# Reordering two helper engines' work: the sums of the first seven-product chunk, and the weights of the last down parts

**Profiler page.** One profiled execution on the slowest core, in us unless ns is written; L12 is line 12 of the kernel. 1 busy time (PEld: TensorE's weight loads), 2 busy tenths in 40 slices (PEclk: granted clock), 3 DMA queues, 4 the chain that ended last, 5 costly groups with the idle time before them and its releaser, 6 DMA issues.

```text
span 2258.3 us, 32421 instructions
## 1 busy us (share of the span) xinstructions
PE 2218.6 (98%) x13130; PEld 1917.2 (85%) x13130; DVE 1629.9 (72%) x2428; ACT 1139.5 (50%) x1843; POOL 0.2 (0%) x4
## 2 busy tenths in 40 slices
PE   9999899999999999999999999999999999899999
PEld 7777899999778899998889878998977767798997
DVE  5655878787676969697777785776765777676774
ACT  5755543444465534354535563543555885543542
POOL 0000000000000000000000000000000000000000
PEclk9999999999999999999999999999999999999999
DMA  4222232232222232232311222322232112222323
GB/s 150 77 84 75 79 108 94 103 112 69 95 92 89 78 112 94 103 111 68 126 60 63 88 80 95 112 94 103 83 120 75 57 57 77 91 94 98 108 85 102
DMA packets 37301, 206.94 MB, mean 92 GB/s; under 512 B 4257, under 2 KB 4769, under 8 KB 17825
## 3 DMA queue, kind: packets, MB, share of 16 engines
q1 hardware_dynamic: 34560, 199.17, 25.2%
q10 hardware_dynamic: 2592, 5.70, 0.8%
HBM read 202.76 MB, written 2.10 MB: 91 GB/s over the span
## 4 chain that ended last, share of the span: by engine, by line
PE 90%; DVE 5%; ACT 3%; issue 1%; DMA 0%; SPq 0%; ACTq 0%; DVEq 0%
PE ps L959 30%; PE ps L346 17%; PE ps L348 17%; PE ps L347 17%; PE ps L1463 2%; DVE low_w L415 1%; PE ps L2663 1%; ACT high_w L394 1%; PE ps L1518 1%; PE ps L1487 1%; PE ps L2194 1%; PE ps L1513 1%; PE ps L2682 1%; PE ps L1479 1%; DVE form_lows_t L656 0%
## 5 line engine op out<-in xcount | busy, mean ns | idle before, releaser
L415 DVE TENSOR_TENSOR low_w<-raw_w,high_w 128x2048 fp32r<-128x2048 f32 (+4 forms) x211 | 420.5, 1994 | 109.8 <-ACT high_w L394 108.6
L394 ACT ACTIVATE high_w<-raw_w 128x2048 fp32r<-128x2048 f32 (+4 forms) x211 | 351.6, 1668 | 137.0 <-DMA raw_w<-in_w_m_dn 90.0
L346 PE MATMUL ps<-ffn_hidh,high_w 128*128 128x512 f32 x864 | 337.8, 391 | 1.0 <-DVE low_w L415 0.4
L347 PE MATMUL ps<-ffn_hidl,high_w 128*128 128x512 f32 x864 | 336.5, 389 | 0.0
L348 PE MATMUL ps<-ffn_hidh,low_w 128*128 128x512 f32 x864 | 336.2, 389 | 0.0
L959 PE MATMUL ps<-forms_th,forms_s 128*128 128x256 f32 x816 | 232.7, 285 | 21.7 <-ACT forms_kept L1005 13.4
L959 PE MATMUL ps<-xh,high_w 128*128 128x256 f32 x816 | 233.4, 286 | 1.2 <-DVE low_w L415 1.2
L959 PE MATMUL ps<-xl,high_w 128*128 128x256 f32 x816 | 232.8, 285 | 0.0
L959 PE MATMUL ps<-xh,low_w 128*128 128x256 f32 x816 | 232.7, 285 | 0.0
L959 PE MATMUL ps<-forms_th,form_lows_s 128*128 128x256 f32 x816 | 232.0, 284 | 0.0
L959 PE MATMUL ps<-form_lows_t,forms_s 128*128 128x256 f32 x816 | 231.9, 284 | 0.0
(11 more groups left out here) (347 smaller groups left out, 4561.5 us busy)
## 6 DMA issues: line engine op xcount, KB each, us to landing
raw_w<-in_w_f_gu SPq DMA_DIRECT2D x44, 1024.0 KB, 4.8
raw_w<-in_w_m_up SPq DMA_DIRECT2D x32, 1024.0 KB, 4.8
raw_w<-in_w_m_dn SPq DMA_DIRECT2D x24, 1024.0 KB, 4.8
raw_w<-in_w_f_dn SPq DMA_DIRECT2D x8, 1024.0 KB, 4.8
raw_w<-in_w_m_dn SPq DMA_DIRECT2D x16, 512.0 KB, 3.4
raw_w<-in_w_b_qk SPq DMA_DIRECT2D x8, 1024.0 KB, 4.8
raw_w<-in_w_f_dn SPq DMA_DIRECT2D x8, 896.0 KB, 4.5
raw_w<-in_w_f_dn SPq DMA_DIRECT2D x16, 448.0 KB, 3.3
```

The costliest lines, as they stand in the source:

```text
L346: pe.matmul(out, sh, mh, start=start, stop=False)
L347: pe.matmul(out, sh, ml, start=False, stop=False)
L394: act.activation(wh[slot][:, 0:elems], raw[slot][:, 0:elems], ACT.Copy).then_inc(w_rounded, 1)
L415: dve.tensor_tensor(wl[slot][:, 0:elems], raw[slot][:, 0:elems], wh[slot][:, 0:elems].bitcast(F32), ALU.subtract).then_inc(w_split, 1)
```

**Timings so far.**

- time, median of 3 runs: 2255.88 us (2255.43 to 2257.61)
- profiled execution: time, span: 2260.14 us, 2258.3 us
- PE busy: 2218.6 us (98%)
- DVE busy: 1629.9 us (72%)
- ACT busy: 1139.5 us (50%)
- chain that ended last: PE 90%, DVE 5%, ACT 3%, issue 1%
- granted TensorE clock, mean: 0.994

**Computes.**

```python
def _swiglu(h, w_gate_up, w_down):
    gu = h @ w_gate_up
    gate, up = gu[..., :D_FF], gu[..., D_FF:]
    return (jax.nn.silu(gate) * up) @ w_down
def sqrelu_mlp(xn, w1, w2):
    return jnp.square(jax.nn.relu(xn @ w1)) @ w2
# first stack, per layer
    h = h + mix
    h = h + _swiglu(_rmsnorm(h, ffn_norm[layer]), f_w_gate_up[layer], f_w_down[layer])
# second stack, per layer (the mixer is gla_mixer, then diff_mixer)
    h = h + mixer(...)
    h = h + sqrelu_mlp(rms_norm(h, mlp_norm[layer]), mlp_w1[layer], mlp_w2[layer])
```

**Change tried.** In the mixer's output projection with forms, the sums of the first seven-product chunk's weights, their rounding and their remainder move from the up stage into the end of the Resid stage, between the steps of the last forms. The steps of the forms are reordered with them, and the next weights' rounding goes ahead of the rounding of the summed squares. In the down parts that end a block (a fold without forms), the weights two chunks ahead are rounded and split before the new residual is rounded and its remainder taken, save in the last chunk. No operation is added or removed.

```diff
-    prepared = {"act": 0, "dve": 0, "sum": 0, "low": 0}
+    prepared = {"act": 0, "dve": 0, "sum": 0, "high": 0, "low": 0}
...
-    def round_weights(act, upto):
-
-        for c in range(prepared["act"], min(upto + 1, len(CHUNKS))):
-            elems, slot = CHUNKS[c][1], c % NS
-            act.wait_ge(w_loaded[slot], 16 * (c // NS + 1))
+    def round_sums(act, upto):
+
+        for c in range(prepared["high"], min(upto + 1, len(CHUNKS))):
+            prepared["high"] = c + 1
             if c in FORM_OF:
                 f = FORM_OF[c]
                 act.wait_ge(Z["summed"], 3 * f + 2)
                 act.activation(s_hi[f % 2][:, :, :], s_raw[f % 2][:, :, :], ACT.Copy).then_inc(Z["rounded"], 1)
-                act.wait_ge(Z["summed"], 3 * f + 3)
+
+    def round_weights(act, upto):
+
+        for c in range(prepared["act"], min(upto + 1, len(CHUNKS))):
+            elems, slot = CHUNKS[c][1], c % NS
+            act.wait_ge(w_loaded[slot], 16 * (c // NS + 1))
+            round_sums(act, c)
+            if c in FORM_OF:
+                act.wait_ge(Z["summed"], 3 * FORM_OF[c] + 3)
             act.activation(wh[slot][:, 0:elems], raw[slot][:, 0:elems], ACT.Copy).then_inc(w_rounded, 1)
             prepared["act"] = c + 1
...
-    def forms_high(act, F, n):
-
-        s = F.s
+    def forms_gain(act, F, n):
+
         if n:
-            wait_for(act, s["formed"], 5 * n)
+            wait_for(act, F.s["formed"], 5 * n)
         for t in range(2):
             act.activation(xf[:, t, :], h[:, 2 * n + t, :], ACT.Copy, scale=F.weight(2 * n + t))\
-               .then_inc(s["formed"].sem, 1)
-        wait_for(act, s["formed"], 5 * n + 5)
+               .then_inc(F.s["formed"].sem, 1)
+
+    def forms_high(act, F, n):
+        wait_for(act, F.s["formed"], 5 * n + 5)
         act.activation(th[:, n, :, :], traw[:, n, :, :], ACT.Copy).then_inc(F.s["fhigh"].sem, 1)
...
     def resid_act(act, R):
 
+        F, end = R.fold, R.st.count - 1
+        forms = F and F.forms
+
         def one(c, n):
-            if R.fold:
-                fold_act(act, R.fold, n)
-                if n == R.st.count - 1 and not R.fold.inner:
-                    sums_high(act, R.fold)
+            if not forms and n < end:
+                round_weights(act, c + 2)
+            if F:
+                fold_act(act, F, n)
             round_weights(act, c + 2)
+            if F and n == end and not F.inner:
+                sums_high(act, F)
             if n and forms:
-                forms_high(act, R.fold, n - 1)
-
-        forms = R.fold and R.fold.forms
+                forms_gain(act, F, n - 1)
+                forms_high(act, F, n - 1)
+
         if forms:
             round_weights(act, R.st.base + 2)
         each_chunk(R.st, one)
         if forms:
-            forms_high(act, R.fold, R.st.count - 1)
+            forms_gain(act, F, end)
+            round_sums(act, R.st.base + end + 1 + PLAIN)
+            forms_high(act, F, end)
...
             dve.tensor_tensor(to, to, made, ALU.add).then_inc(R.added.sem, 1)
-            if R.fold:
-                fold_dve(dve, R.fold, n)
-                if n == R.st.count - 1 and not R.fold.inner:
-                    sums_low(dve, R.fold)
-            sum_weights(dve, c + 2)
+            if not F:
+                return
+            if not forms and n < end:
+                split_weights(dve, c + 2)
+            if forms and n > 1:
+                forms_low(dve, F, n - 2)
+            fold_dve(dve, F, n)
             split_weights(dve, c + 2)
+            if n == end and not F.inner:
+                sums_low(dve, F)
             if n and forms:
-                if n > 1:
-                    forms_low(dve, R.fold, n - 2)
-                forms_dve(dve, R.fold, n - 1)
-
-        forms = R.fold and R.fold.forms
+                forms_dve(dve, F, n - 1)
+
         split_weights(dve, R.st.base + (2 if forms else 1))
         each_chunk(R.st, one)
         if forms:
-            forms_low(dve, R.fold, R.st.count - 2)
-            forms_dve(dve, R.fold, R.st.count - 1)
-            forms_low(dve, R.fold, R.st.count - 1)
+            sum_weights(dve, R.st.base + end + 1 + PLAIN)
+            forms_low(dve, F, end - 1)
+            forms_dve(dve, F, end)
+            split_sums(dve, R.st.base + end + 1 + PLAIN)
+            forms_low(dve, F, end)
```

More of the change, by code:

```diff
@@ L382, in sum_weights @@
             dve.tensor_tensor(w[:, A21, :], to[:, S2, :], w[:, A12, :], ALU.add).then_inc(Z["summed"], 1)
+    def round_sums(act, upto):
+        for c in range(prepared["high"], min(upto + 1, len(CHUNKS))):
+            prepared["high"] = c + 1
+            if c in FORM_OF:
+                f = FORM_OF[c]
+                act.wait_ge(Z["summed"], 3 * f + 2)
+                act.activation(s_hi[f % 2][:, :, :], s_raw[f % 2][:, :, :], ACT.Copy).then_inc(Z["rounded"], 1)
     def round_weights(act, upto):
@@ L388, in round_weights @@
             act.wait_ge(w_loaded[slot], 16 * (c // NS + 1))
+            round_sums(act, c)
             if c in FORM_OF:
-                f = FORM_OF[c]
-                act.wait_ge(Z["summed"], 3 * f + 2)
-                act.activation(s_hi[f % 2][:, :, :], s_raw[f % 2][:, :, :], ACT.Copy).then_inc(Z["rounded"], 1)
-                act.wait_ge(Z["summed"], 3 * f + 3)
+                act.wait_ge(Z["summed"], 3 * FORM_OF[c] + 3)
             act.activation(wh[slot][:, 0:elems], raw[slot][:, 0:elems], ACT.Copy).then_inc(w_rounded, 1)
@@ L860, in resid_act @@
         if forms:
-            forms_high(act, R.fold, R.st.count - 1)
+            forms_gain(act, F, end)
+            round_sums(act, R.st.base + end + 1 + PLAIN)
+            forms_high(act, F, end)
     def resid_dve(dve, R):
+        F, end = R.fold, R.st.count - 1
+        forms = F and F.forms
         def one(c, n):
             par = R.pair(c)
-            if not R.fold:
+            if not F:
                 split_weights(dve, c + 1)
```

**Effect.** The edit saved 1.3% of the run time.

The changed kernel takes 2227.19 us (2226.88 to 2227.96, 4 runs), the kernel before 2256.14 us over its 4 runs beside it: 28.9 us less, ratio 0.9871 with a 95% interval of 0.9854 to 0.9888. The forecast was 2237.0 us with a range down to 2230.5 us.

The account below looks back on a forecast made before the run. PE, busy nearly all the time, bounds the kernel; its idle time can be won. 16.4 us in the blocks plus 3.3 in the down parts, less one: 2255.9 - 18.9 = 2237.0 us, range 2230.5 to 2245.0.

Parts of the forecast that it names:

- waits twice at each first seven-product chunk: At four chunks, PE waits for the sums' remainder and then the first product's PSUM copy: 8.3 + 13.4 = 21.7 us.
- was to keep about 2 us in each block: At the first copy out of PSUM, a wait of about 2 us stays because PE also arrives sooner.
- The copy 4.1 us sooner in each block: First seven-product chunks: weight remainder, next chunk's sums and copy come 4.1 us sooner per block, 16.4 us in all.
- the forms end about where they did: With durations laid out in the new order, the forms' end hardly moves; the sums' remainder is ready some 5 us sooner.
- the sums moved into the gaps: First block: sums fill DVE's idle 1.13 and 1.12 us during the forms' rounding; ACT had idled another 1.97 us.
- The down parts at 3.3 us: Last down parts: next stage's weights rounded and split over 2 us sooner, taking 3.3 of 4.6 us of PE waits.
- the 1 us set aside for shifts absorbed: Whole kernel: one us given back from the summed gain of 19.7 us for shifts that later stages absorb.
- The way to slower: Early weights delay input tiles in three last down parts, forms' remainders delay plain chunks: 1.2 us per step, 2268 us; slower 0.01.

**Why the forecast had the direction right and the size wrong.**

The main cause of the 28.9 us (2227.19 us for 2256.14) is that DVE and ACT reach the first copy out of PSUM in each of the four MLP blocks 4.9 us sooner, 19.6 us in all, for TensorE had stood waiting for it. With the forms and sums reordered alone the kernel took 2233.7 us, about 23 us less than before. The reordered down parts alone took it to 2249.3 us, 7.5 us less.

- **That TensorE bounds the kernel and waits twice at each first seven-product chunk: right.** The wait for the sums' remainder (8.3 us in four) vanished. The wait for the copy was to keep about 2 us in each block, and kept 1.7 to 2.4. But the forecast took its 16.4 us out of the 21.7 us of these two waits, which leaves 1.3 us a block, not 2. The two rows gave back 13.6 us while the copies came 19.6 us sooner: they aren't all of the path. It also holds 1.2 us of waits for the chunk's own weights' remainder, which are gone, and in blocks 2 and 3 a stretch at half clock ahead of the copy, which had shortened the wait for it.
- **The copy 4.1 us sooner in each block, 16.4 us in all: too small.** It comes 4.9 us sooner (27.78 us after the last add for 32.68, the same difference in all four blocks), 19.6 us. The step that failed is "the forms end about where they did": with the sums put between them they still end 17.9 us after the add instead of 18.8, and the sums' remainder is ready 7.5 us sooner, not 5.
- **That the sums moved into the gaps make the gain in the blocks: about half of it.** With the sums put back where they were, and the rest of the new order kept, the kernel took 2240.4 us. So, with the new order of the forms in place, moving them is worth 13.2 us, and 2.25 of the 4.9 us of each block. The other 2.65 us come from the order of the forms' steps, which was run as one. By the rows of the first block, about 2.1 us of it is that the next weights are rounded while DVE sums the squares (ACT had idled 1.49 us there), and about 0.5 us that the forms' remainder no longer stands between a rounding and the next forms.
- **The down parts at 3.3 us: too small by half.** They are worth 6.5 to 7.5 us. The step read only idle time that the matmul rows show (4.6 us of waits for low_w). In the second layer's last down part the round of DVE and ACT took 5.23 us for a chunk that TensorE finishes in 4.76, with DVE idle 0.79 us for ACT's rounding of the residual; TensorE lost 0.47 us in each of seven chunks, and the part was 3.4 us longer, where those rows show 0.8. The weight loads' own waits there were 5.5 us; over the whole program they fell from 13.2 to 2.9. In the first layer's, 0.8 us was given back in a new wait for the summed squares' remainder, which now stands behind the weights; the 1 us set aside for shifts absorbed was of that size.
- **TensorE's clock: left out.** Behind the waits in the kernel before TensorE ran at 1.2 GHz for 3.4 us at a time, in the fourth block for 6.8 us. Where no other wait followed that could take up the delay, this cost by estimate 1.7 us (first block), 3.0 us (fourth) and 1.7 us (behind the 1.91 us wait of the first layer's down part), 6.4 us; the changed kernel has one such stretch, 1.7 us. The difference is 4.7 us. That the idle time causes it was tested: with matmuls whose result nobody reads put into those waits, the order otherwise as before and the copies no sooner, the kernel took 3.0 us less (ratio 0.9988, interval 0.9980 to 0.9997), and of the stretches at the waits one was left. The mean granted clock rose from 0.996 to 0.999 in both this and the changed kernel. The Trainium skill, "TensorE: Matmul & The Clock Gate", section "Why this matters for your kernels", says the same, that TensorE's idle gaps bring its clock down to half; this trace agrees on that, with granted clock 0.5 behind a gap of 1.91 us. The page names longer gaps than this one, which had the half clock behind it all the same; the measurement decides.
- **The way to slower**, input tiles held up by the weights, did not happen: the 0.8 us wait in the first layer's last down part is all that the rows show of it.

The sum by the traces: 19.6 + 4.7 + (8.9 - 1.7, the three down parts less the clock already counted) = 31.5 us, for 28.9 us by the medians. The traced execution of before was 4.0 us over its median, so part of this sum is that execution's own. For the clock the better figure is the 3.0 us of the test with matmuls in the waits, as its mean granted clock was that of the changed kernel; its interval is 0.7 to 4.5 us. With it the sum is 19.6 + 3.0 + 7.2 = 29.8 us.

The forecast's gain of 18.9 us was thus about 10 us short in three terms of like size: 3.2 us at the copies (19.6 for 16.4), about 4 us in the down parts without the clock (7.2 for 3.3), and about 3 us of clock that it didn't count. Its sum also has a slip without weight: 19.7 less one is 18.7, which ends at 2237.2 us.

**What to carry to other kernels.**

When one engine is nearly always busy, look for idle time of the helper engines that lies on the path to its waits, and put work into it that stands behind. Measure the path of the helper engines from one fixed event to the next (here: last add to first copy), since the waits along it can trade places. Look at the weight loads' waits and at the pace of each repeated round too, not at the matmul waits alone: half a microsecond in every chunk does not show there. Then read the granted clock behind each wait, and count its cost only where no further wait follows that takes it up.

**What the runs showed of the hardware.**

A gap of 1.91 us between matmuls was followed by 3.4 us at half clock, and so was one of 2.4 us in the changed kernel's fourth block; one of 2.3 us in its third block was not. So the length of a gap alone did not decide it here. Matmuls that filled only half of the waits removed most of these stretches, though 2.2 us gaps remained. A 128x128 float32 matmul of ones by ones, 0.376 us at the start of the kernel before (12 in 4.51 us), took about 0.26 us in the waits (5 in 1.28 us). In the changed kernel the same 12 at the start took 5.49 us, so the time at the start isn't a fixed one; what sets it was not tested.
